# One router pass for all token tiles, the shared expert beside it, and slot tables built tile by tile from two one-hot matrices

## The edit

The logits of all tiles go to one bank of PSUM, ScalarE takes their exponentials in one instruction, and VectorE runs one router over all tiles at once. ScalarE copies the second half of the shared product out of PSUM, and GpSimd, not VectorE, multiplies the two halves. TensorE has a fixed order of shared and router products. The barrier between the position products and the tables is taken out. A one-hot matrix is built for two tiles; those of tiles 2 and 3 are written over them as the table products of tiles 0 and 1 end. The table products go tile by tile (four columns for each of 64 experts) and sum up in one bank. The gates of the tokens are worked out after the one-hot matrices. The extra pass for crowded experts gets the same order.

```diff
         mask = r.take(NT * E).rearrange("p (i e) -> p i e", i=NT)
-        gates = r.take(E)
...
-        onehot = r3.take(NT * E * CAP // 2, BF16).rearrange("p (i s e) -> p i s e", i=NT, e=E)
+        onehot = r3.take(2 * E * CAP // 2, BF16).rearrange("p (i s e) -> p i s e", i=2, e=E)
...
                     sp.wait_ge(ms["h_out"], seen(ms["h_out"], 16))
-                end_phase(sp, "sp")
...
                 def h_turn(i):
                     pe.wait_ge(h_ready, seen(h_ready))
-                    turn_tile(mh[:, i % 2, :], 2 * (i % 2)).then_inc(hT_sum, 1)
-
-                h_turn(0)
-                for i in range(nt):
-                    pe.wait_ge(hT_ready, turned + i + 1)
-                    own = slice(i * P, (i + 1) * P)
+                    if i >= 1:
+                        pe.wait_ge(hT_ready, copied + i)
+                    turn_tile(mh[:, i % 2, :], 0).then_inc(hT_sum, 1)
+
+                def logits(i):
+                    pe.wait_ge(hT_ready, copied + i + 1)
                     for k in range(KD):
-                        last = mm(pb[:, 4, 0:E], hT[:, k, own], rw[:, k, :], start=(k == 0), stop=(k == KD - 1))
+                        last = mm(pb[:, 4, i * E:(i + 1) * E], hT[:, k, i * P:(i + 1) * P], rw[:, k, :], start=(k == 0), stop=(k == KD - 1))
                     last.then_inc(ms["logit_sum"], 1)
+
+                def shared_gate_up(i):
+
+                    if i >= 1:
+                        pe.wait_ge(ms["shg_ready"], shared + i)
                     for k in range(KD):
-                        last = mm(pb[:, 5, :], hT[:, k, own], sh_gu[:, :, k, :], start=(k == 0), stop=(k == KD - 1))
+                        last = mm(pb[:, 5, :], hT[:, k, i * P:(i + 1) * P], sh_gu[:, :, k, :], start=(k == 0), stop=(k == KD - 1))
                     last.then_inc(ms["shgu_sum"], 1)
+
+                def shared_down(i):
+
+                    pe.wait_ge(ms["act_ready"], shared + i + 1)
+                    for k in range(2):
+                        last = tr(pb[:, 1, k * P:(k + 1) * P], sh_act[:, i % 2, k * P:(k + 1) * P], ident)
+                    last.then_inc(ms["aT_sum"], 1)
                     if i == 0:
                         pe.wait_ge(y_used, seen(y_used, nt))
-                    if i + 1 < nt:
-                        h_turn(i + 1)
-                    pe.wait_ge(ms["act_ready"], seen(ms["act_ready"]))
-                    for k in range(2):
-                        last = tr(pb[:, 4, k * P:(k + 1) * P], sh_act[:, k * P:(k + 1) * P], ident)
-                    last.then_inc(ms["aT_sum"], 1)
-                    pe.wait_ge(ms["aT_ready"], seen(ms["aT_ready"]))
-                    if i >= 1:
-                        pe.wait_ge(ms["sh_ready"], seen(ms["sh_ready"]))
+                    else:
+                        pe.wait_ge(ms["sh_ready"], shared + i)
+                    pe.wait_ge(ms["aT_ready"], shared + i + 1)
                     for c in range(2):
                         for k in range(2):
                             last = mm(pb[:, 6 + c, :], sh_aT[:, k, :], sh_dn[:, k, c * 512:(c + 1) * 512], start=(k == 0), stop=(k == 1))
                     last.then_inc(ms["dn_sum"], 1)
+
+                def positions():
+
+                    pe.wait_ge(ms["mask_ready"], seen(ms["mask_ready"]))
+                    for i in range(nt):
+                        for j in range(i + 1):
+                            mm(pb[:, 0, i * E:(i + 1) * E], before_bf if j == i else ones_bf, mask_bf[:, j, :], start=(j == 0), stop=(j == i))
+                    for j in range(nt):
+                        last = mm(pb[:, 0, nt * E:(nt + 1) * E], ones_bf, mask_bf[:, j, :], start=(j == 0), stop=(j == nt - 1))
+                    last.then_inc(ms["pos_sum"], 1)
+
+                def table(i):
+
+                    for e in range(E):
+                        last = mm(pb[:, 0, 4 * e:4 * e + 4], onehot[:, i % 2, :, e], meta[:, i, e, :], start=(i == 0 and e == 0), stop=(i == nt - 1 and e == E - 1))
+                    return last
+
+                def table_step(i):
+                    pe.wait_ge(ms["onehot_ready"], seen(ms["onehot_ready"]))
+                    table(i).then_inc(ms["tab_sum"], 1)
+
+                shared = seen(ms["shg_ready"], 0)
+                h_turn(0)
+                logits(0)
+                h_turn(1)
+                logits(1)
+                shared_gate_up(0)
+                if nt > 2:
+                    h_turn(2)
+                    logits(2)
+                    shared_gate_up(1)
+                    h_turn(3)
+                    logits(3)
+                    shared_down(0)
+                    shared_gate_up(2)
+                    shared_down(1)
+                    positions()
+                    shared_gate_up(3)
+                    shared_down(2)
+                    table_step(0)
+                    shared_down(3)
+                    for i in range(1, nt):
+                        table_step(i)
+                else:
+                    shared_gate_up(1)
+                    shared_down(0)
+                    positions()
+                    shared_down(1)
+                    for i in range(nt):
+                        table_step(i)
+                for nm in ("shg_ready", "act_ready", "aT_ready", "sh_ready"):
+                    seen(ms[nm], nt)
+                pe.wait_ge(ms["sh_ready"], seen(ms["sh_ready"], 0))
                 seen(hT_ready, nt)
-                pe.wait_ge(ms["sh_ready"], seen(ms["sh_ready"]))
-
-                pe.wait_ge(ms["mask_ready"], seen(ms["mask_ready"], nt))
-                for i in range(nt):
-                    for j in range(i + 1):
...
-                pe.wait_ge(ms["onehot_ready"], seen(ms["onehot_ready"]))
-                tables(ms["tab_sum"])
                 end_phase(pe, "pe")
...
                 def turned(i):
                     act.wait_ge(hT_sum, seen(hT_sum))
-                    ac(hT[:, :, i * P:(i + 1) * P], pb[:, 2 * (i % 2):2 * (i % 2) + 2, :].rearrange("p b (k t) -> p (b k) t", k=4), ACT.Copy
-                       ).then_inc(hT_ready, 1)
-
-                turned(0)
-                for i in tiles_of(l):
-                    act.wait_ge(ms["logit_sum"], seen(ms["logit_sum"]))
-                    if i >= 1:
-                        act.wait_ge(ms["mask_ready"], seen(ms["mask_ready"]))
-                    ac(ex, pb[:, 4, 0:E], ACT.Exp, scale=-1.0).then_inc(ms["ex_ready"], 1)
+                    ac(hT[:, :, i * P:(i + 1) * P], pb[:, 0:2, :].rearrange("p b (k t) -> p (b k) t", k=4), ACT.Copy).then_inc(hT_ready, 1)
+
+                def gate_up_out(i):
+
                     act.wait_ge(ms["shgu_sum"], seen(ms["shgu_sum"]))
-                    ac(sh_sg, pb[:, 5, 0:FF], ACT.Silu).then_inc(ms["shg_ready"], 1)
-                    if i + 1 < len(tiles_of(l)):
-                        turned(i + 1)
+                    if i >= 2:
+                        act.wait_ge(ms["act_ready"], shared + i - 1)
+                    ac(sh_sg[:, i % 2], pb[:, 5, 0:FF], ACT.Silu)
+                    ac(sh_up[:, i % 2], pb[:, 5, FF:2 * FF], ACT.Copy).then_inc(ms["shg_ready"], 1)
+
+                def shared_out(i):
+
                     act.wait_ge(ms["aT_sum"], seen(ms["aT_sum"]))
-                    ac(sh_aT.rearrange("p k t -> p (k t)"), pb[:, 4, 0:2 * P], ACT.Copy).then_inc(ms["aT_ready"], 1)
+                    ac(sh_aT.rearrange("p k t -> p (k t)"), pb[:, 1, 0:2 * P], ACT.Copy).then_inc(ms["aT_ready"], 1)
                     act.wait_ge(ms["dn_sum"], seen(ms["dn_sum"]))
                     ac(acc[:, i, :], pb[:, 6:8, :].rearrange("p b n -> p (b n)"), ACT.Copy).then_inc(ms["sh_ready"], 1)
-                seen(ms["mask_ready"])
-                end_phase(act, "act")
+
+                def logits_out():
+
+                    act.wait_ge(ms["logit_sum"], seen(ms["logit_sum"], nt))
+                    ac(ex.rearrange("p i e -> p (i e)")[:, 0:nt * E], pb[:, 4, 0:nt * E], ACT.Exp, scale=-1.0).then_inc(ms["ex_ready"], 1)
+
+                shared = seen(ms["act_ready"], 0)
+                turned(0)
+                turned(1)
+                if nt > 2:
+                    gate_up_out(0)
+                    turned(2)
+                    gate_up_out(1)
+                    turned(3)
+                    logits_out()
+                    for i in range(2):
+                        shared_out(i)
+                        gate_up_out(i + 2)
+                    for i in range(2, nt):
+                        shared_out(i)
+                else:
+                    logits_out()
+                    for i in range(nt):
+                        gate_up_out(i)
+                    for i in range(nt):
+                        shared_out(i)
+                seen(ms["act_ready"], nt)
                 end_phase(act, "act")
...
                     if i == 1 and nt > 2:
                         ffn_norm(0)
-                    if i == 1 or nt == 2:
+                    if i >= 1 or nt == 2:
```

(187 more changed lines are left out.)

51 lines of the change are left out of this document (11 added, 40 removed).

## The program it belongs to

```python
def moe_ffn(h, p):
    T, D = h.shape
    scores = jax.nn.sigmoid((h @ p['router_w']).astype(jnp.float32))
    sel = scores + p['router_bias'].astype(jnp.float32)
    per_group = N_EXPERTS // N_GROUPS
    group_score = lax.top_k(sel.reshape(T, N_GROUPS, per_group), 2)[0].sum(-1)
    _, group_idx = lax.top_k(group_score, TOPK_GROUPS)
    group_mask = jax.nn.one_hot(group_idx, N_GROUPS, dtype=jnp.float32).sum(1)
    expert_mask = jnp.repeat(group_mask, per_group, axis=1) > 0
    _, expert_idx = lax.top_k(jnp.where(expert_mask, sel, -jnp.inf), TOP_K)
    gate = jnp.take_along_axis(scores, expert_idx, axis=1)
    gate = gate / jnp.sum(gate, -1, keepdims=True) * ROUTED_SCALE
    ...
    slot_tok = jnp.full((n_slots,), T, jnp.int32).at[dest].set(flat_tok[order])
    slot_gate = jnp.zeros((n_slots,), jnp.float32).at[dest].set(flat_gate[order])
    ...
    def expert_block(acc, blk):
        tok, g, e = blk
        yb = swiglu(h_pad[tok], p['exp_w_gate'][e], p['exp_w_up'][e], p['exp_w_down'][e])
        return acc.at[tok].add(yb.astype(jnp.float32) * g[:, None]), None
    ...
    shared = swiglu(h, p['sh_w_gate'], p['sh_w_up'], p['sh_w_down'])
    return (acc[:T] + shared.astype(jnp.float32)).astype(h.dtype)
```

## Where the time went without the edit

| what | us |
|---|---|
| median of 3 runs | 2557.57 |
| the profiled execution, its time | 2553.7 |
| the profiled execution, its span | 2551.6 |
| busy: TensorE products / VectorE / ScalarE / GpSimd | 2080.0 / 862.8 / 357.1 / 377.2 |
| layer 0: first router product, first one-hot matrix, first table product, clearing of the gather buffer | 657.99, 736.79, 754.64, 778.38 |
| layer 1: the same four | 1859.42, 1902.61, 1911.66, 1924.10 |

### One profiled run, no edit

The page is one execution under the profiler, slowest core; times in us unless marked ns, Lnnn a source line. Parts: engine busy times, 40 slices in busy tenths (PEclk is TensorE's granted clock), DMA queues, the critical chain, the costliest instruction groups (busy, mean ns, idle before and its releaser), DMA issues.

```text
span 2551.6 us, 40567 instructions
## 1 busy us (share of the span) xinstructions
PE 2080.0 (82%) x15579; PEld 1189.8 (47%) x15579; DVE 862.8 (34%) x1924; ACT 357.1 (14%) x724; POOL 377.2 (15%) x560
## 2 busy tenths in 40 slices
PE   3997897788857889889888588777857989999992
PEld 1332566664434444444444255566534444445441
DVE  3112267664671111111111734576472111111114
ACT  0111431111210001111010014111110101111110
POOL 0000000001101222222222110000002222222221
PEclk7998899999877999999999799898977999999996
DMA  9766010003007999999996920100207999999993
GB/s 370 255 245 215 0 42 2 11 2 121 25 27 264 386 385 390 377 364 373 373 376 261 346 92 1 42 2 11 105 17 303 402 381 386 392 378 373 371 359 134
DMA packets 150810, 571.69 MB, mean 224 GB/s; under 512 B 26735, under 2 KB 36847, under 8 KB 116768
## 3 DMA queue, kind: packets, MB, share of 16 engines
q1 hardware_dynamic: 125520, 530.03, 54.4%
q0 software_dynamic: 24576, 37.82, 4.3%
q10 hardware_dynamic: 592, 2.11, 0.2%
HBM read 569.75 MB, written 46.24 MB: 241 GB/s over the span
## 4 chain that ended last, share of the span: by engine, by line
PE 51%; DMA 28%; DVE 11%; issue 3%; ACT 3%; SPq 2%; POOL 1%; POOLq 0%; DVEq 0%; ACTq 0%
DMA arena<-in_exp_w_up_dram 24%; PE pb L1271 10%; PE pb L830 7%; PE pb L1290 3%; PE pb L1274 3%; PE pb L809 2%; PE pb L1013 2%; PE pb L777 2%; PE pb L1104 2%; PE pb L1221 1%; PE pb L1254 1%; PE pb L1105 1%; PE pb L898 1%; PE pb L864 1%; PE pb L909 1%
## 5 line engine op out<-in xcount | busy, mean ns | idle before, releaser
L1274 PE MATMUL pb<-arena 128*64 128x256 f32 x3072 | 357.1, 383 | 13.4 <-DMA arena<-in_exp_w_up_dram 12.8
L1271 PE MATMUL pb<-arena 128*128 128x512 f32 x512 | 268.1, 682 | 88.6 <-DMA arena<-in_exp_w_up_dram 86.2
L1274 PEld LDWEIGHTS pb<-arena 128*64 128x64 f32 x3072 | 216.9, 135 | 135.7 <-issue 36.5
L2112 DVE TENSOR_TENSOR arena<-arena,pb 128x128 f32<-128x128 f32 (+1 forms) x128 | 41.4, 323 | 681.5 <-ACT arena L1561 672.3
L809 PE MATMUL pb<-arena 128*128 128x128 f32 x1136 | 157.5, 283 | 94.8 <-DVE arena L1602 68.0
L1271 PEld LDWEIGHTS pb<-arena 128*128 128x128 f32 x512 | 109.0, 219 | 227.5 <-issue 227.4
L2155 POOL TENSOR_TENSOR arena<-arena 128x8 f32<-128x8 f32 (+1 forms) x41 | 69.8, 1701 | 906.4 <-DVE arena L1801 453.2
L809 PEld LDWEIGHTS pb<-arena 128*128 128x128 f32 x1136 | 128.5, 143 | 156.4 <-issue 89.5
L830 PE MATMUL pb<-arena 128*128 128x464 f32 (+3 forms) x480 | 186.8, 547 | 3.4 <-ACT arena L1371 3.4
L1290 PE MATMUL pb<-arena 128*64 128x512 f32 x768 | 186.0, 604 | 1.6 <-DVE arena L2118 1.6
L1561 ACT ACTIVATE arena<-pb 128x128 f32<-128x128 f32 (+1 forms) x128 | 39.3, 307 | 948.4 <-PE pb L1274 490.0
(11 more groups left out here) (296 smaller groups left out, 2679.6 us busy)
## 6 DMA issues: line engine op xcount, KB each, us to landing
arena<-in_exp_w_gate_dram SPq DMA_DIRECT2D x128, 1024.0 KB
arena<-in_exp_w_up_dram SPq DMA_DIRECT2D x128, 1024.0 KB
arena<-in_exp_w_down_dram SPq DMA_DIRECT2D x128, 1024.0 KB, 22.2
arena<-in_ada_w_dram SPq DMA_DIRECT2D x40, 1024.0 KB, 7.6
arena<-y_rows SPq DMA_DIRECT2D x36, 512.0 KB, 7.0
arena<-mod_rows SPq DMA_DIRECT2D x17, 512.0 KB, 6.6
arena<-in_ada_w_dram SPq DMA_DIRECT2D x4, 2048.0 KB, 14.0
arena<-in_w_in_dram SPq DMA_DIRECT2D x4, 1920.0 KB, 19.1
```

What stands on the lines that cost most here:

```text
L1271: last = mm(pb[:, 2 + j % 2, :], gT[:, j % 2, k, :], ring_gu[:, j, :, k, :], start=(k == 0), stop=(k == KD - 1))
L1274: last = mm(pb[f * FEW:(f + 1) * FEW, 2 + j % 2, 0:FF], gT_few[:, j % 2, k, :], ring_gu[:, j, :, k, f * P:(f + 1) * P], start=(k == 0), st ...
```

## A guess before measuring

The stage between output projection and first gather was taken to bound the walk's start, with TensorE setting the pace in layer 0. Savings of 24 us (layer 0) and 11 us (layer 1) sum to 35: 2522 us, range 2508 to 2537.

## On the chip

The edit saved 1.3% of the run time.

The kernel takes 2524.77 us (median of 4 runs, 2518.85 to 2529.23) against 2556.94 us before (4 runs, 2553.5 to 2559.59): ratio 0.9874, 95% interval 0.9849 to 0.9898, or 32 us less. The profiled execution's span is 2517.1 us, 34.5 us less than before.

What follows compares the result with a forecast made beforehand.

Steps and rivals of the forecast that it cites:

- What the stage loses, the kernel loses: Both layers, output projection to first gather: the whole expert walk starts when this stage ends, so its saving is the kernel's.
- Layer 0, 24 us from TensorE as the pace setter: Layer 0's stage: 89 us of TensorE work plus some 8 us of waits; end near 760 instead of 783.7.
- The waits in that sum: Layer 0, TensorE: some 8 us of waits for the moved product on GpSimd and for the ring of two one-hot matrices.
- Each tile's router holds up the next tile: Kernel before: each tile's router, about 10 us, waits for that tile's shared product and holds up the next tile.
- One router of about 18 us in place of four of 10: Layer 0, VectorE: four tile routers become one of about 18 us; wide instructions cost by columns, narrow ones mostly by start.
- One-hot matrices and tables overlap: Before, all one-hot matrices (17.7 us) precede all table products (22.8 us); overlapping them gives 3 us more in layer 1.
- The gates overlap the tables: Gates, now behind the one-hot matrices, overlap the tables; in layer 0 tables end near 755 instead of 777.5.
- Layer 1, 11 us: Layer 1's stage: ranks, gates and clearing of the gather buffer end near 1918 instead of 1929.4, 11 us saved.
- logits of both tiles end near 1868: Layer 1, TensorE: both tiles' logits end near 1868, then the router of two takes 11 us.
- The other half of the forecast for this layer: Layer 1: position products queue behind two gate-and-up products and one down product, to about 1888.5 instead of 1896.8.
- The sum of 35 us: Whole kernel: layer 0's 24 us and layer 1's 11 us, all on the path; the walk's 3 MB per expert untouched.

## Looking back

### Why the prediction was right in its sum and wrong in layer 1

The forecast was 2522 us, 35 less than before; 2524.77 us, 32 less, was measured. The main cause: in layer 0, between the output projection and the expert walk, TensorE's idle time is filled with the shared expert's products, and the table products no longer wait for all one-hot matrices. That idle time fell from 41.0 to 13.1 us and the stage from 125.7 to 101.7 us. The largest piece of it had been one wait of 23.8 us between the position products and the first table products; the first tables now come 12.2 us behind the positions, not 24.4, with shared products in between. With all shared products put ahead of the logits, and every other part of the change kept, TensorE was idle for 41.1 us again and that stage took 119.9 us, 18.2 more. That kernel took 2561.9 us, no less than before (ratio 1.0023, interval 1.0001 to 1.0044); another 16.5 us of its loss are in layer 1, where this order makes TensorE wait for both tiles and then for the router.

**What the stage loses, the kernel loses: right.** With 25.5 us of needless clearing put ahead of the walk of layer 0 the kernel took about 26 us more, and that walk 615.5 us. Between the kernels before and after the walks nearly kept their length: 616.0 and 614.4 us in layer 0, 622.2 and 621.2 in layer 1.

**Layer 0, 24 us from TensorE as the pace setter: right.** The forecast had 89 us of products and 8 of waits, tables done near 755 and the stage's end near 760. The products were busy for 88.6 us, TensorE ran with gaps of 1.1 us at most from the second tile's logits at 666.9 to the end of the tables near 755, and the stage ended at 762.0. VectorE's router (694.3 to 710.5) now lies over 16 us of shared products. The Trainium skill's page "Perfetto Trace Analysis", section "Optimization Strategy", says that a kernel whose busiest engine changes over time may gain by interleaving those regimes; the trace agrees, with these 16 us.

**The waits in that sum: near in size, wrong in cause.** The forecast put its 8 us down to the product moved to GpSimd and to the pair of one-hot matrices. TensorE's gaps up to the end of the tables add up to 6.3 us, and all of them end with a copy by ScalarE: three of 1.1 us for a transposed tile, four of 0.6 to 0.9 us for the transposed product. None ended with GpSimd. VectorE waited 5.4 us to write the fourth matrix over the second, but the table products of tiles 1 to 3 ran for 17.1 us without a gap.

**Each tile's router holds up the next tile: true only in small part.** From the first product to the position products of the old kernel TensorE was busy for 61.4 of 72.2 us. Its waits for VectorE there were four of 0.3 to 2.8 us and, for the last tile's router, one of 3.6 us. The position products came 19.8 us earlier mostly because 13.8 us of TensorE's work were moved behind them.

**One router of about 18 us in place of four of 10: right in size, and a smaller part.** It took 16.2 us. Of the 40 us before, some 14 were the gates, which now come later and take 7.4 us. An equality over 384 columns took 0.56 us before, one over 1536 takes 1.76, so four narrow ones cost 0.48 us more than a wide one: about 0.16 us for each instruction beside its columns. With narrow instructions again the router took 25.6 us, layer 0's stage 8.3 us more, and the kernel 2529.7 us, 5 more, which is within the spread of the runs. The Trainium skill's page "VectorE: DVE Perf Modes", section "The TRN2 errata — SBUF-src ops pay a fixed extra latency per instruction", gives (columns + 151) / 0.96 ns for an fp32 addition of two tensors; for these equalities that is an estimate of 0.557 and 1.757 us, and the trace agrees with 0.56 and 1.76.

**One-hot matrices and tables overlap: right.** Done alone in the old kernel, the overlap took 13.3 us from layer 0's stage and 4.6 from layer 1's, and the kernel took 2539.2 us (ratio 0.9929), 17 us less. Within the whole change it is not a further 18 us: the time between positions and first matrix is filled with shared products as well, so the parts share one idle time and their gains do not add up. In layer 0 this overlap alone gave 13.3 us, undoing the batch of the router cost 8.3 and putting the shared products first cost 18.2: 39.8 together, where the whole change gave 24.0.

**The gates overlap the tables: right in layer 0, not in layer 1.** In layer 0 the gates end at 755.8, beside the last tables. In layer 1 the tables end at 1886.6 and the gates at 1889.7, and the clearing of the gather buffer comes after them, while VectorE had been idle for 11.0 us until the position products were done. Moving the gates there was not tried.

**Layer 1, 11 us: wrong, it was 3.8.** The failed step is "logits of both tiles end near 1868", 18 us after the first normalisation at 1849.8. I had taken the second tile to be normalised straight behind the first. But the residual addition of its output projection comes between them, so TensorE got it 17.4 us after the stage's start (1837.46 against 1820.08), idle for 4.1 us before, with the first tile's shared product held behind the second tile's logits. Both logits ended 24.1 us after the first normalisation began, 6 us late, and the position products started 45.1 us after it where the forecast had 38.7. These 6.4 us are most of the 7.6 by which the layer missed its forecast. The other half of the forecast for this layer held: the positions queued behind two gate-and-up products and a down product. The masks were ready at 1854.6 and their products started at 1865.2, 10.6 us later. With the positions put first there, ahead of the second gate-and-up product, the stage fell from 75.8 to 65.9 us and the kernel took 2513.6 us.

**The rest.** The two stages make 27.8 of the 34.5 us between the two profiles, and 2.6 more are in the two walks. The mixer of layer 1 took 443.7 us in place of 450.1 with the same 4040 products and the same code; its granted clock, a mean over the levels of 1.2 and 2.4 GHz, was 0.90 in place of 0.87. With the tables alone changed in the old kernel it was 451.8 us at 0.86; in the other variants of the new kernel it was 443.9 (narrow router), 444.0 (shared products first), 446.8 (later walk) and 448.0 us (positions first), at 0.88 to 0.89. The part of the span ahead of layer 0's stage was 2.4 us longer. The sum of 35 us was therefore close to the measured 32 partly by luck: this stretch, which the forecast left out, made up for what layer 1 lacked. Whether the change brings the higher clock is open.

### What to carry to other kernels

Where a serial chain on one engine (here the router on VectorE) gates a long stage, look for work on the other engine that nothing needs yet, and put it behind what the chain waits for and beside the chain; but put whatever the chain will ask for next ahead of that filler, as an engine that works in order makes it wait for all of it. Gains of parts that fill the same idle time do not add: count the idle time once. When several tiles are merged, date each tile's arrival from the trace, with what stands between the tiles.

### What the runs showed that was not expected

A clearing of 4096 columns that waits for the instruction before it cost 4.39 us, not its 3.47 us: the profile shows 0.92 us of idle time ahead of each of them. Other VectorE steps that wait in the same way follow each other with gaps of 0.03 to 0.04 us: the three wide steps of the gates start at 750.46, 752.26 and 754.05 and last 1.76, 1.76 and 1.75 us. From one start to the next a clearing takes 1.07 ns for each of its columns, and an equality 1.04 ns for each column more (1.76 against 0.56 us, 1536 against 384 columns). So the 0.92 us may be time in which the clearing already runs and its row does not show it; no run tests this.

GpSimd's product of 256 columns of the shared expert took 0.73 us (0.84 for the last tile of layer 0), against 0.60 us on VectorE before, where it read one factor from PSUM.

Filled time is not all gained: the filled stage had 88.6 us of busy TensorE against 84.7 before, for the same products. In the changed kernel the down products of tiles 0 and 3 in layer 0 took 6.40 and 6.72 us, at a granted clock of 0.57 and 0.54, near the lower level of 1.2 GHz; those of tiles 1 and 2 took 3.67 us each, in stretches whose granted clock was 1.00. Ahead of the first TensorE had run transposes and logits with gaps of 1.1 and 0.6 us, ahead of the last the first tile's table products.
